# Spreading the gated merges of a hybrid mixer layer over its hg, attention and delta stages, with the next layer's modulation inside attention

## The chip, the cores and the metric

The kernel runs on one core of a Trainium2 chip. The metric is the device time of one execution in microseconds (us), all float32. Engines by their names in the rows: PE (TensorE matmuls; a float32 matmul leaves two records, so "x16" is eight matmuls), DVE (VectorE), ACT (ScalarE), POOL (GpSimd), SP (SyncE, which here only issues transfers; SPq, ACTq and POOLq are the issuing queues).

## The reference, cut to what matters

Two layers run over 256 context tokens and 512 latent tokens; layer 1 needs outputs for the latent tokens only. Per layer:

```
mod = silu(c) @ w_ada[l] + b_ada[l]            # 6*1024 columns; shift and scale before the mixer, the rest later
h = modulate(rmsnorm(x), shift, scale)
p = split_cols(h @ w_in)
ya, yb, yc, yd = retention(p), hgrn2(p), attention(p), gated_delta(p)     # 256 columns each
m = sum over n of sigmoid(h @ w_merge[n]) * (y[n] @ w_branch[n])          # w_merge[n]: 1024 x 1024
x = x + gate * rmsnorm(m @ w_out)
x = x + gate2 * rmsnorm(expert_choice_moe(modulate(rmsnorm(x), ...)))
```

## The kernel before, in words

Tokens come in tiles of 128: six in layer 0, the four latent ones in layer 1 (`out_tiles`). A layer runs one stage after the other: norm, projections of the retention (ret) and hg branches, ret stage, attention projection, hg stage, attention stage, delta projections, delta (gd) stage, merge stage, output projection, mixture of experts. Each engine has one program in this order, and engines meet only at semaphores.

**Weights** of everything up to the experts stream through `ring`, three slots of 2 MB (`Plan`, items and jobs; `stream_sp` on SP, line 455 on). An item is a 1024 x 512 piece of weights: of `w_ada` (12 per layer), `w_in`, `w_merge` (8 per layer: branch n, column half) or `w_out`. Item n lies in slot n % 3 and is loaded when the last job of item n-3 is done. "gdwork" is an item that nothing is loaded into: the delta stage works in its slot.

**A merge job** makes one tile's gated product for one branch n and one column half: eight matmuls of h against w_merge (the gate), a sigmoid on ACT, two matmuls of y[n] against w_branch, a product on DVE, and an add on POOL. Layer 0 has 48 such jobs, layer 1 has 32. Branches 0 and 1 (`EARLY`) run in the attention stage (`at_pe`, L1436 and L1442), one job in each of its 24 (16) steps; a step is one head of one tile: scores (L1452), row maximum and scaling (DVE L1375, L1376), exp (ACT L1408), transposes of the step before (L1460), products with v of the one before that (L1470). Their sum is kept in DRAM (`m_part`). Branches 2 and 3 (`LATE`) run in the merge stage (`merge_pe`, L2186 and L2189).

**Modulation.** A `w_ada` item is one `mod_mm` (eight matmuls into four groups of 32 rows, L575), an ACT copy (L598) and a `mod_turn` (four small matmuls, L583). Layer 0's twelve run before the first norm is finished; layer 1's twelve run in layer 0's delta stage, six of them between its score tiles.

**The hg stage** (`hg_pe`) has a step for each tile and direction, 12 in layer 0 and 8 in layer 1: sums (L1205), factors on ACT, DVE and POOL, scores (L1236, L1243) of the step before; in every second step also `own` (L1262, L878), which waits for DVE's L1111 and POOL's sum L1082, and the next tile's tail sums and transposes (L1215, L1225).

**The delta stage** (`gd_pe`): six score tiles (L1916 to L1924), their blocks stored to and loaded from DRAM by ACT's queue, a substitution of 31 steps on DVE (L1581, L1584) and two copies (L1702), 24 stores on SP (L1547), loads into gdwork (L1569), then the chain that starts with the matmuls L1955. POOL clears gdwork (L1636) before those loads.

Of the kernel before, what the change touches and what calls it, by code (L numbers as in the profile page):

```python
# [156 lines left out]
MOD_ITEMS = 6 * D // SLOTW  # L157


EARLY, LATE = (0, 1), (2, 3)  # L160


class Plan:
# [3 lines left out]
    def __init__(self):  # L167
# [3 lines left out]
        self.start, self.experts = [], []  # L171
        for L in range(DEPTH):
            self.start.append(len(self.items))
            if L == 0:
                self.modulation(0)
            for g in ("ret", "hg", "at", "gd"):
                for s, (c0, w) in enumerate(GROUP_SLOTS[g]):
                    self.item(L, g, s)
                    for j in proj_jobs(L, c0, w):
                        self.job(L, g, s, j)  # L180
                        self.proj_no[L, g, s, j] = self.proj
                        self.proj += 1
                    self.free(L, g, s)
                self.proj_end[L, g] = self.proj
                if g == "at":
                    self.merges(L, EARLY)
            if L + 1 < DEPTH:
                self.modulation(L + 1)
            self.item(L, "gdwork")
            self.merges(L, LATE)  # L190
            self.item(L, "out", 0)
            self.item(L, "out", 1)
# [5 lines left out]
            self.experts.append(len(self.items))  # L198

    def merges(self, L, branches):  # L200
        for n in branches:
            for half in range(2):
                self.item(L, "merge", n, half)
# [5 lines left out]
    def modulation(self, L):  # L209
        for c in range(MOD_ITEMS):  # L210
# [4 lines left out]
    def item(self, *key):  # L215
        self.item_no[key] = len(self.items)
        self.items.append(key)

# [22 lines left out]
    "hg_qx": 12, "hg_sums": 12, "hg_tail": 6, "hg_turn": 6, "hg_turn_evac": 6, "merge_sum": 36,  # L241
# [6 lines left out]
def build(nc, A, out):  # L248
    plan = Plan()
    ctx = ExitStack()  # L250
    with ctx:
# [43 lines left out]
        modraw = sb("modraw", [P, 96])  # L295
# [99 lines left out]
        def setup_sp(sp):  # L395
            for dst, src in load_list():
                sp.dma_start(dst, src).then_inc(sem("setup_loaded"), 16)

        def setup_pe(pe):
            pe.wait_ge(sem("setup_loaded"), 16 * N_SETUP)  # L400
# [41 lines left out]
        def slot_of(n):  # L442
            return n % RING

        def unloaded(n):

            return sum(m < n and slot_of(m) == slot_of(n) for m in (plan.item_no[L, "gdwork"] for L in range(DEPTH)))

        def loaded_value(n):
            return 16 * (n // RING + 1 - unloaded(n)) + 16 * EXPERTS * (n >= plan.start[1])  # L450

        def stream_sp(sp, L):

            for n in range(plan.start[L], plan.experts[L]):
                key = plan.items[n]
                if key[1] == "gdwork":
                    gd_store_sp(sp, L)
                    for i in range(2):
                        gd_load_sp(sp, L, i)
                    continue  # L460
                if L and n < plan.start[L] + 2:
                    sp.wait_ge(sem("down_jobs"), 2 * EXPERTS * (L - 1) + 2 * (EXPERTS - 2) + n - plan.start[L] + 1)
                elif L and n < plan.start[L] + 3:
                    sp.wait_ge(sem("up_jobs"), 2 * EXPERTS * (L - 1) + 2 * (EXPERTS - 1) + 1)
                elif n - RING == plan.item_no[L, "gdwork"]:
                    sp.wait_ge(sem("gd_fin"), before(L, "gd_fin") + 2 * NT)
                elif n >= RING:
                    sp.wait_ge(sem("jobs_done"), plan.item_free[n - RING])
                src = weight_ap(key)
                dst = ring[:, slot_of(n), 0:src.shape[1], 0:src.shape[2]]  # L470
                sp.dma_start(dst, src).then_inc(sem(f"slot{slot_of(n)}_loaded"), 16)
                if key == (L, "merge", 1, 0):
                    for r in range(4):
                        load_branch(sp, L, r // 2, r % 2)
                elif key == (L, "merge", 2, 1):
                    for i in range(2, NT):
                        gd_load_sp(sp, L, i)
                    for half in range(2):
                        load_branch(sp, L, 2, half)
                elif key[1:3] == ("merge", 3):  # L480
                    load_branch(sp, L, 3, key[3])

        def w_branch(n, half):

            home = regC if n == 1 else T
            return home[:, D * half:D * half + D].rearrange("p (k c) -> p k c", k=2)

        def load_branch(sp, L, n, half):
            if n in EARLY:
                sp.wait_ge(sem("yT"), ended("yT", L, "hg") + 1)  # L490
            elif n == 2:
                sp.wait_ge(sem("yT"), ended("yT", L, "gd") + 1)
            else:
                sp.wait_ge(sem("jobs_done"), plan.job_no[L, "branch", n - 1, half, NT - 1])
            sp.dma_start(w_branch(n, half), A["w_branch"][L, n].rearrange("(k p) n -> p k n", p=P)[:, :, SLOTW * half:SLOTW * half + SLOTW]).then_inc(sem(f"branch{2 * (n == 1) + half}_loaded"), 16)

        def moe_slot(L, m):

            m %= MOE_RING
            if m < RING:  # L500
                return ring[:, slot_of(plan.experts[L] + m)].rearrange("p k c -> p (k c)").rearrange("p (k n) -> p k n", k=4)
# [3 lines left out]
        def moe_sem(L, m):  # L505

            m %= MOE_RING
            return sem(f"slot{slot_of(plan.experts[L] + m)}_loaded" if m < RING else f"moe{m}_loaded")

        def moe_loads(L, m):  # L510

            m %= MOE_RING
            n = plan.experts[L] + m
            return 16 * EXPERTS * L + (16 * (n // RING - unloaded(n)) if m < RING else 0)

        def moe_sp(sp, L):
# [5 lines left out]
            n0, jobs = plan.experts[L], 2 * EXPERTS * L  # L522
            sp.wait_ge(sem("jobs_done"), plan.item_free[n0 - 3])
            load(0, gate, 0, 0)
            sp.wait_ge(sem("jobs_done"), plan.item_free[n0 - 2])
            load(1, gate, 0, 1)
            sp.wait_ge(sem("jobs_done"), plan.item_free[n0 - 1])
# [26 lines left out]
        def branch_loads(L, n):  # L554

            return 16 * (L + 1 if n == 1 else 3 * L + {0: 1, 2: 2, 3: 3}[n])
# [9 lines left out]
        MODP = yT[:, 7, TOK - SLOTW:TOK]  # L566

        def mod_mm(pe, L, c):

            w = wait_item(pe, L, "ada", c)  # L570
            if L or c:
                pe.wait_ge(sem("mod_evac"), MOD_ITEMS * L + c)
            for k in range(KB):
                g = 32 * (k % 4)
                ins = nc.tensor.matmul(psum[g:g + 32, 0, :], csil[:, k, :], w[:, k, :], start=(k < 4), stop=(k >= 4))  # L575
            ins.then_inc(sem("jobs_done"), 1)

        def mod_turn(pe, L, c):

            pe.wait_ge(sem("mod_evac"), MOD_ITEMS * L + c + 1)  # L580
            for f in range(4):
                o = 2 * (4 * c + f)
                ins = nc.tensor.matmul(psum[:, 1, o:o + 2], MODP[:, P * f:P * f + P], tab("sel")[:, 0:2], start=True, stop=True)  # L583
            ins.then_inc(sem("mod_turned"), 1)

        def mod_pe(pe, L):
            pe.wait_ge(sem("vecs_ready"), 5)
            for c in range(MOD_ITEMS):
# [3 lines left out]
            mod_turn(pe, L, MOD_ITEMS - 1)  # L592

        def mod_evac(act, L, c):
            act.wait_ge(sem("jobs_done"), plan.job_no[L, "ada", c])
            if L or c:
                act.wait_ge(sem("mod_turned"), MOD_ITEMS * L + c)
            nc.scalar.activation(MODP, ps(0), ACT.Copy).then_inc(sem("mod_evac"), 1)  # L598

        def mod_keep(act, L):  # L600
            act.wait_ge(sem("mod_turned"), MOD_ITEMS * (L + 1))
            if L:
                act.wait_ge(sem("mod_ready"), L)
            nc.scalar.activation(modraw[:, :], ps(1, 96), ACT.Copy).then_inc(sem("mod_raw"), 1)

        def mod_act(act, L):
            for c in range(MOD_ITEMS):
                mod_evac(act, L, c)
            mod_keep(act, L)

        def mod_dve(dve, L):
# [2093 lines left out]
```

## Time and profile before

| | us |
|---|---|
| median of 3 runs (lowest to highest) | 3883.45 (3882.29 to 3883.64) |
| the profiled execution | 3888.08 |
| its span, first to last instruction | 3886.3 |
| PE busy | 3196.1 (82%) |
| weight loads of PE (beside the matmuls) | 1620.5 (42%) |
| DVE, ACT, POOL busy | 839.2, 794.5, 585.3 |

The chain of work that ended last lies 70% on PE, 11% on transfers, 7% on DVE, 5% on ACT. Where the stages begin, in us from the span's start (layer 0 / layer 1): first projections 102 / 2178, hg stage 379 / 2432, attention stage 523 / 2548, delta projections 800 / 2745, score tiles 912 / 2848, merge stage 1180 / 3074, output projection 1416 / 3234, experts 1567 / 3347.

To read the rows: a timeline row is start, duration, engine, line, operation, out<-in, size, count, and in brackets how long the engine had been idle and who released it. A row of the stage table is from:to and its length, then busy us of PE, PE's weight loads, DVE, ACT and POOL with counts, the granted clock of PE (1.00 is the upper level, 2.4 GHz, 0.50 the lower, 1.2 GHz), the busy share of the DMA engines, GB/s.

### The profile page before, as it was taken

What the parts mean: (1) busy time and instruction counts of PE and PEld (TensorE: products, weight loads), DVE (VectorE), ACT (ScalarE), POOL (GpSimd) and SP (SyncE); (2) the same over time, 40 slices, a digit from 0 to 9 for tenths busy, and PEclk for the clock granted to TensorE, in tenths of its full rate; (3) what the DMA queues carried; (4) which work ended last, traced back from release to release, by engine and by line L of the source; (5) the groups of instructions that cost most, each with busy time, mean ns of one, the idle gap of its engine ahead of it and who ended that gap; (6) DMA issues with size and microseconds to landing.
All of it is one profiled execution on the core that took longest, in us unless ns stands there. A gap on an engine that the chain in (4) does not pass through costs nothing.

```text
span 3886.3 us, 40957 instructions
## 1 busy us (share of the span) xinstructions
PE 3196.1 (82%) x17118; PEld 1620.5 (42%) x17118; DVE 839.2 (22%) x1871; ACT 794.5 (20%) x1331; POOL 585.3 (15%) x852
## 2 busy tenths in 40 slices
PE   5997879996588995899998696789936898677774
PEld 2454545563473442333333354455626544222221
DVE  1003432223431014110110203422262201300001
ACT  2103333323111024000000303333231204000001
POOL 0010320102112100121221010410022210111111
PEclk8998789998779987999999898799977798799998
DMA  9111000115303104899998110011003221799997
GB/s 373 37 46 41 2 22 33 44 61 194 115 6 125 49 27 168 300 389 385 385 386 306 77 54 28 23 44 42 24 17 77 77 76 73 294 404 395 404 403 273
DMA packets 234476, 609.86 MB, mean 157 GB/s; under 512 B 47724, under 2 KB 56768, under 8 KB 234208
## 3 DMA queue, kind: packets, MB, share of 16 engines
q1 hardware_dynamic: 199328, 543.23, 36.5%
q0 software_dynamic: 21184, 61.48, 5.1%
q10 hardware_dynamic: 13824, 3.15, 0.4%
q8 instruction: 103, 1.69, 0.2%
q14 instruction: 37, 0.30, 0.0%
HBM read 571.65 MB, written 36.18 MB: 156 GB/s over the span
## 4 chain that ended last, share of the span: by engine, by line
PE 70%; DMA 11%; DVE 7%; ACT 5%; SPq 3%; issue 2%; POOL 1%; ACTq 0%; DVEq 0%; POOLq 0%
PE psum L2334 16%; PE psum L721 12%; DMA ring<-w_exp_down 7%; PE psum L1436 7%; PE psum L2186 7%; PE psum L2218 4%; PE psum L717 3%; SPq L519 2%; PE psum L2189 2%; PE psum L1442 2%; PE psum L1452 1%; PE psum L1205 1%; PE psum L1470 1%; PE psum L1999 1%; DMA ring<-w_ada 1%
## 5 line engine op out<-in xcount | busy, mean ns | idle before, releaser
L2334 PE MATMUL psum<-ring,regA 128*32 128x256 f32 (+1 forms) x3072 | 453.3, 502 | 59.5 <-DMA ring<-w_exp_up 36.6
L721 PE MATMUL psum<-ring,hy 128*128 128x512 f32 (+3 forms) x1312 | 472.0, 523 | 23.4 <-ACT regA L754 20.1
L2334 PE MATMUL psum<-hy,regA 128*32 128x256 f32 (+1 forms) x3072 | 444.0, 495 | 55.7 <-DMA hy<-w_exp_gate 29.5
L721 PEld LDWEIGHTS psum<-ring,hy 128*128 128x128 f32 x1312 | 253.6, 196 | 239.7 <-issue 200.2
L2334 PEld LDWEIGHTS psum<-hy,regA 128*32 128x32 f32 (+1 forms) x3072 | 151.8, 124 | 345.7 <-issue 255.3
L2334 PEld LDWEIGHTS psum<-ring,regA 128*32 128x32 f32 (+1 forms) x3072 | 150.7, 125 | 343.1 <-issue 229.8
L1436 PE MATMUL psum<-ring,hy 128*128 128x512 f32 x640 | 283.4, 596 | 0.0
L2186 PE MATMUL psum<-ring,hy 128*128 128x512 f32 x640 | 281.2, 592 | 0.0
L2186 PEld LDWEIGHTS psum<-ring,hy 128*128 128x128 f32 x640 | 121.6, 190 | 153.0 <-issue 153.0
L1436 PEld LDWEIGHTS psum<-ring,hy 128*128 128x128 f32 x640 | 118.6, 190 | 134.5 <-issue 134.5
L2430 DVE TENSOR_TENSOR regA<-regA,psum 128x512 f32<-128x512 f32 (+1 forms) x48 | 27.3, 596 | 600.7 <-PE psum L2334 600.7
L2218 PE MATMUL psum<-ring,hy 128*128 128x512 f32 x320 | 142.4, 605 | 0.0
L717 PE MATMUL psum<-hy,ring 128*128 128x512 f32 (+1 forms) x352 | 118.2, 495 | 0.0
L2454 ACT ACTIVATE regA<-psum 128x512 f32<-128x512 f32 (+1 forms) x48 | 23.5, 527 | 401.0 <-PE psum L2334 401.0
L2144 DVE TENSOR_TENSOR regB<-regB,psum 128x512 f32<-128x512 f32 x40 | 27.5, 688 | 352.4 <-PE psum L2189 300.0
L1955 PE MATMUL psum<-ring,regB 32*32 32x32 f32 x384 | 14.7, 227 | 104.9 <-DMA ring<-gd_invT 91.4
L2472 ACT ACTIVATE regA<-psum,T 128x512 f32<-128x512 f32 (+1 forms) x48 | 27.8, 613 | 330.7 <-PE psum L2334 330.7
L1317 POOL TENSOR_TENSOR regB<-regB,cq 128x512 f32<-128x512 f32 x20 | 25.3, 1264 | 462.7 <-DVE cq L1364 462.7
L2096 POOL TENSOR_TENSOR regA<-regA,regB 128x512 f32<-128x512 f32 x40 | 50.5, 1263 | 290.8 <-DVE regB L2144 290.8
L2218 PEld LDWEIGHTS psum<-ring,hy 128*128 128x128 f32 x320 | 61.7, 195 | 75.1 <-issue 75.1
L717 PEld LDWEIGHTS psum<-hy,ring 128*128 128x128 f32 x352 | 66.9, 190 | 50.5 <-issue 45.0
L2114 ACT ACTIVATE regB<-psum 128x512 f32<-128x512 f32 x40 | 23.9, 597 | 313.4 <-PE psum L2186 313.4
(424 smaller groups left out, 3966.7 us busy)
## 6 DMA issues: line engine op xcount, KB each, us to landing
hy<-w_exp_gate SPq DMA_DIRECT2D x60, 2048.0 KB, 13.4
ring<-w_exp_down SPq DMA_DIRECT2D x60, 2048.0 KB, 11.9
ring<-w_exp_up SPq DMA_DIRECT2D x32, 2048.0 KB, 12.1
hy<-w_exp_up SPq DMA_DIRECT2D x32, 2048.0 KB, 15.9
ring<-w_ada SPq DMA_DIRECT2D x24, 2048.0 KB, 11.0
ring<-w_merge SPq DMA_DIRECT2D x16, 2048.0 KB, 8.4
ring<-w_in SPq DMA_DIRECT2D x12, 2048.0 KB, 8.7
ring<-w_out SPq DMA_DIRECT2D x4, 2048.0 KB, 8.9
```

What stands on the lines that cost most here:

```text
L519: sp.dma_start(moe_slot(L, m), moe_weight_ap(name, L, e, hf)).then_inc(moe_sem(L, m), 16)
L717: ins = nc.tensor.matmul(ps(n % 2, toks.stop - toks.start), wt[:, k, P * f:P * f + P], hT[:, k, toks], start=(k == 0), stop=(k == KB - 1))
L721: ins = nc.tensor.matmul(psum[:, n % 2, a:b], hT[:, k, tok_tile(j)], wt[:, k, a:b], start=(k == 0), stop=(k == KB - 1))
L1205: ins = nc.tensor.matmul(ps(2 + pair), HZ[:, i, 256 * d + P * pair:256 * d + P * pair + P], sums[d], start=True, stop=True)
L1436: ins = nc.tensor.matmul(ps(6), hT[:, k, tok_tile(i)], wm[:, k, :], start=(k == 0), stop=(k == KB - 1))
L1442: ins = nc.tensor.matmul(ps(7), yT[:, 2 * n + k, tok_tile(i)], wb[:, k, :], start=(k == 0), stop=(k == 1))
L1452: ins = nc.tensor.matmul(psum[:, b + k0 // 512, 0:k1 - k0], QT[rows, h % 2, tok_tile(i)], KT[rows, k0:k1], start=True, stop=True)
L2096: nc.gpsimd.tensor_tensor(cols, cols, MP[r % 2], ALU.add).then_inc(sem("merge_sum"), 1)
L2186: ins = nc.tensor.matmul(ps(r % 2), hT[:, k, tok_tile(i)], wm[:, k, :], start=(k == 0), stop=(k == KB - 1))
L2189: ins = nc.tensor.matmul(ps(2 + r % 2), yT[:, 2 * n + k, tok_tile(i)], wb[:, k, :], start=(k == 0), stop=(k == 1))
L2218: ins = nc.tensor.matmul(ps(b + half), mT[:, k, tok_tile(i)], wt[half][:, k, :], start=(k == 0), stop=(k == KB - 1))
L2334: ins = nc.tensor.matmul(psum[cn * g:cn * g + cn, bank + j, 0:width], x[:, 4 * hf + k, c0:c0 + cn], w[:, k, width * g:width * g + width], ...
```

## The change

- Layer 0's modulation comes in two parts: the four items that the first norm needs (`MOD_HEAD`) stay ahead of it; the other eight go one each into the first eight projection slots of layer 0 (`mod_mm` behind the third job of the slot, `mod_turn` behind the fifth).
- Merge branch 0 moves into the hg stage, one job a step; branch 1 stays in the attention stage, in every second step; branch 2 moves into the delta stage, all its jobs behind the score tiles; branch 3 stays in the merge stage.
- The next layer's 12 modulation items move from the delta stage into the other steps of layer 0's attention stage, all through one slot of the ring.
- Sums: SP stores branch 0's products to `m_part`, loads them back (`M_early`) after the hg stage for branch 1's adds, and branch 2's products are added to `m_part` in DRAM by an accumulating transfer that POOL issues. Gate and product buffers of the hg and delta stages, and the branch weights used there, lie in the ring slots "hgwork" and "gdwork". The plan now names the slot of each item.
- In the hg stage gate and branch share one PSUM bank, and the backward keys are transposed in a step of their own (`turn_back`).

```diff
-EARLY, LATE = (0, 1), (2, 3)
+IN_HG, IN_AT, IN_GD, LATE = (0,), (1,), (2,), (3,)
+MOD_HEAD = 2 * D // SLOTW
@@ proj_pe
+                    if c and at == 2:
+                        mod_mm(pe, L, c)
+                    elif c and at == 4:
+                        mod_turn(pe, L, c)
@@ hg_pe
+            def gate(r):
+                n, half, i = merge_keys(L, IN_HG)[r]
+                wm = wait_item(pe, L, "merge", n, half)
+                if r:
+                    pe.wait_ge(sem("merge_prod"), merge_before(L) + r)
+                for k in range(KB):
+                    ins = nc.tensor.matmul(ps(1), hT[:, k, tok_tile(i)], wm[:, k, :], start=(k == 0), stop=(k == KB - 1))
+                ins.then_inc(sem("jobs_done"), 1)
...
+            tail_and_turn(steps[0][0])
             for n in range(len(steps) + 1):
                 if n < len(steps):
                     sums_of(n)
+                    gate(n)
+                    if n % 2 == 1:
+                        turn_back(steps[n][0])
                 if n >= 1:
                     score(n - 1)
                     if n % 2 == 0:
                         own(steps[n - 1][0])
-                if n == 0:
-                    pe.wait_ge(sem("proj_evac"), plan.proj_end[L, "at"])
-                    tail_and_turn(steps[0][0])
-                elif n % 2 == 1 and n < len(steps) - 1:
+                if n < len(steps):
+                    branch(n)
+                if n % 2 == 1 and n < len(steps) - 1:
                     tail_and_turn(steps[n + 1][0])
@@ hg_act, in each step behind the exps
+                act.wait_ge(sem("jobs_done"), plan.job_no[(L, "merge") + merge_keys(L, IN_HG)[n]])
+                if n >= 2:
+                    act.wait_ge(sem("merge_prod"), merge_before(L) + n - 1)
+                nc.scalar.activation(work_views(L, "hgwork")[0][n % 2], ps(1), ACT.Sigmoid).then_inc(sem("merge_gate"), 1)
@@ at_pe
-                if m < len(steps):
-                    merge_job(m)
+                if m < len(steps) and m % 2 == 0:
+                    merge_job(*at_keys(L)[m // 2])
+                    if m and L + 1 < DEPTH:
+                        mod_turn(pe, L + 1, m // 2 - 1)
+                elif m < len(steps) and L + 1 < DEPTH:
+                    mod_mm(pe, L + 1, m // 2)
@@ gd_pe, behind the score tiles
-                if i < mods:
-                    mod_mm(pe, L + 1, i)
-                    mod_turn(pe, L + 1, i)
-            for c in range(NT, mods):
-                mod_mm(pe, L + 1, c)
-                mod_turn(pe, L + 1, c)
+            for k in range(len(jobs)):
+                merge_job(k)
@@ gd_dve
+            def product(k):
+                r, (n, half, i) = jobs[k]
+                ME, MP = work_views(L, "gdwork")
+                dve.wait_ge(sem("merge_gate"), merge_before(L) + r + 1)
+                dve.wait_ge(sem("jobs_done"), plan.job_no[L, "branch", n, half, i])
+                if k >= 2:
+                    dve.wait_ge(sem(f"prod_added{k % 2}"), prod_moved(L, k - 2))
+                nc.vector.tensor_tensor(MP[k % 2], ME[r % 2], ps(1), ALU.mult).then_inc(sem("merge_prod"), 1)
             dve.wait_ge(sem("gd_zeroed"), 2 * L + 1)
+            for k in range(3):
+                product(k)
             dve.wait_ge(sem("gd_blocks_loaded"), 16 * 2 * NT * (L + 1))
-            gd_substitute_dve()
+            gd_substitute_dve({2 + 3 * q: k for q, k in enumerate(range(3, len(jobs)))}, product)
@@ gd_act
+            gate(0)
             store_blocks(NT - 1)
+            gate(1)
+            load_blocks(NT - 2)
+            gate(2)
+            load_blocks(NT - 1)
+            for k in range(3, len(jobs)):
+                gate(k)
@@ gd_pool
-            pool.wait_ge(sem("jobs_done"), plan.item_free[plan.item_no[L, "gdwork"] - RING])
+            for k in range(len(jobs)):
+                add_product(k)
+            pool.wait_ge(sem("jobs_done"), plan.job_no[(L, "branch") + jobs[-1][1]])
+            for parity in range(2):
+                pool.wait_ge(sem(f"prod_added{parity}"), prod_moved(L, len(jobs) - 2 + parity))
             nc.gpsimd.memset(gd_work(L)[:, 0:3072], 0.0).then_inc(sem("gd_zeroed"), 1)
```

## Rows read from the trace of the kernel before

**Rows 1.** Busy time by stage: start-up, and layer 0's attention stage.

```profile
37.00:102.00 65.00, 46.74 (x309) 23.63 (x306) 9.37 (x32) 15.33 (x36) 0.00 (x0) 0.84 0.99 384
...
523.00:800.00 277.00, 275.88 (x897) 138.80 (x898) 58.61 (x109) 95.21 (x121) 18.52 (x18) 1.00 0.10 37
```

**Rows 2.** Timeline of PE at start-up: modulation items, the last turn.

```profile
39.00 1.92 PE L575 MATMUL psum<-ring,csil 128*32 128x512 f32 x16 [0.84 <-ACT hy L598]
40.86 1.05 PE L583 MATMUL psum<-cst,hy 128*128 128x2 f32 x8
...
44.60 1.05 PE L583 MATMUL psum<-cst,hy 128*128 128x2 f32 x8
...
90.19 1.05 PE L583 MATMUL psum<-cst,hy 128*128 128x2 f32 x8 [0.75 <-ACT hy L598]
```

**Rows 3.** Chain that ended last: first and last of layer 0's 24 late gates.

```profile
1190.58 6.87 PE psum L2186 x16
...
1387.99 6.87 PE psum L2186 x16
```

**Rows 4.** Timeline of PE in layer 0's hg stage.

```profile
385.48 3.50 PE L1205 MATMUL psum<-cst,regB 128*128 128x512 f32 x4 [3.69 <-ACT regA L1185]
...
399.11 1.97 PE L1262 MATMUL psum<-regB,T 128*128 128x64 f32 x8 [2.26 <-POOL T L1082]
...
402.06 3.74 PE L1205 MATMUL psum<-cst,regB 128*128 128x512 f32 x4
...
409.57 1.88 PE L1205 MATMUL psum<-cst,regB 128*128 128x512 f32 x4
...
415.93 1.97 PE L1262 MATMUL psum<-regB,T 128*128 128x64 f32 x8 [2.26 <-POOL T L1082]
...
451.69 1.97 PE L1262 MATMUL psum<-regB,T 128*128 128x64 f32 x8 [4.08 <-POOL T L1082]
```

**Rows 5.** Timeline of PE in attention: context steps' gates, latent steps' scores.

```profile
543.55 7.08 PE L1436 MATMUL psum<-ring,hy 128*128 128x512 f32 x16
...
553.57 7.08 PE L1436 MATMUL psum<-ring,hy 128*128 128x512 f32 x16
...
685.70 1.56 PE L1452 MATMUL psum<-cq 64*128 64x512 f32 x4
...
697.91 1.55 PE L1452 MATMUL psum<-cq 64*128 64x512 f32 x4
```

**Rows 6.** Timeline of ACT in attention: the exp of a latent step.

```profile
700.68 0.90 ACT L1408 ACTIVATE regA<-psum,small 128x768 f32<-128x768 f32 x1 [2.48 <-DVE small L1376]
```

**Rows 7.** Timeline of PE in the delta stages: first scores, last, first matmuls behind the substitution.

```profile
911.67 3.78 PE L1916 MATMUL psum<-T,cst 128*128 128x512 f32 x4 [1.50 <-POOL T L1624]
...
1021.15 1.35 PE L1955 MATMUL psum<-ring,regB 32*32 32x32 f32 x32 [31.92 <-DMA ring<-gd_invT]
...
2848.30 3.78 PE L1916 MATMUL psum<-T,cst 128*128 128x512 f32 x4 [1.50 <-POOL T L1624]
...
2872.12 0.49 PE L1924 MATMUL psum<-regA 64*128 64x128 f32 x4
...
2934.68 1.35 PE L1955 MATMUL psum<-ring,regB 32*32 32x32 f32 x32 [57.68 <-DMA ring<-gd_invT]
```

**Rows 8.** Timeline of DVE in the delta stages: end of a substitution, and its inner steps.

```profile
1000.84 1.02 DVE L1702 COPY regB<-T 96x1024 f32<-96x1024 f32 x1
...
2896.66 0.41 DVE L1581 TENSOR_TENSOR regB<-T,regB 96x255 f32<-96x255 f32 x1
...
2911.14 0.28 DVE L1581 TENSOR_TENSOR regB<-T,regB 96x135 f32<-96x135 f32 x1
...
2914.34 1.02 DVE L1702 COPY regB<-T 96x1024 f32<-96x1024 f32 x1
```

**Rows 9.** Transfers of a merge item: issue queue, count, size, us to landing.

```profile
ring<-w_merge SPq DMA_DIRECT2D x16, 2048.0 KB, 8.4
```

**Rows 10.** Landing of the experts' accumulating transfers, issued by POOL.

```profile
DMA to landing us min/median/max: 3.6/8.0/12.1
```

More of the change, by code:

```diff
@@ L171, in __init__ @@
         self.start, self.experts = [], []
+        self.slot, self.prev, self.loads, self.order, self.moe_slots = [], [], [], list(range(RING)), []
         for L in range(DEPTH):
@@ L185, in __init__ @@
                 if g == "at":
-                    self.merges(L, EARLY)
-            if L + 1 < DEPTH:
-                self.modulation(L + 1)
+                    self.item(L, "hgwork")
+                    self.merges(L, IN_HG)
+                    self.attention_merges(L)
             self.item(L, "gdwork")
-            self.merges(L, LATE)
-            self.item(L, "out", 0)
-            self.item(L, "out", 1)
+            self.merges(L, IN_GD)
+            self.merges(L, LATE, [self.held(L, "merge", 2, half) for half in range(2)])
+            self.item(L, "out", 0, slot=self.held(L, "gdwork"))
+            self.item(L, "out", 1, slot=self.held(L, "merge", 3, 0))
             for i in out_tiles(L):
@@ L198, in __init__, with merges @@
             self.experts.append(len(self.items))
-    def merges(self, L, branches):
+            self.order = [self.held(L, *key) for key in (("merge", 3, 1), ("out", 0), ("out", 1))]
+            self.moe_slots.append(self.order)
+    def merges(self, L, branches, slots=(None, None)):
         for n in branches:
             for half in range(2):
-                self.item(L, "merge", n, half)
+                self.item(L, "merge", n, half, slot=slots[half])
                 for i in out_tiles(L):
@@ L207, in merges, with attention_merges, held, modulation @@
                 self.free(L, "merge", n, half)
-    def modulation(self, L):
-        for c in range(MOD_ITEMS):
+    def attention_merges(self, L):
+        gates, mods = self.held(L, "merge", 0, 0), self.held(L, "merge", 0, 1)
+        self.item(L, "merge", 1, 0, slot=gates)
+        self.item(L, "merge", 1, 1, slot=self.held(L, "hgwork"))
+        for r, (n, half, i) in enumerate(merge_keys(L, IN_AT)):
+            self.job(L, "merge", n, half, i)
+            self.job(L, "branch", n, half, i)
+            if L + 1 < DEPTH:
+                self.item(L + 1, "ada", r, slot=mods)
+                self.job(L + 1, "ada", r)
+                self.free(L + 1, "ada", r)
+            if i == out_tiles(L)[-1]:
+                self.free(L, "merge", n, half)
+        self.order = [gates, mods, self.held(L, "hgwork")]
+    def held(self, *key):
+        return self.slot[self.item_no[key]]
+    def modulation(self, L, first, end):
+        for c in range(first, end):
             self.item(L, "ada", c)
@@ L213, in modulation, with item @@
             self.free(L, "ada", c)
-    def item(self, *key):
+    def item(self, *key, slot=None):
+        if slot is None:
+            slot = self.order[0]
+        self.order = [q for q in self.order if q != slot] + [slot]
+        before = [n for n in range(len(self.items)) if self.slot[n] == slot]
         self.item_no[key] = len(self.items)
         self.items.append(key)
+        self.slot.append(slot)
+        self.prev.append(before[-1] if before else None)
+        self.loads.append((self.loads[before[-1]] if before else 0) + (key[1] not in ("hgwork", "gdwork")))
     def job(self, *key):
@@ L459, in stream_sp @@
                         gd_load_sp(sp, L, i)
[L460 to L475, printed above, removed]
+                    later.add(load_now(sp, L, "merge", 3, 1))
                     for i in range(2, NT):
```

410 lines of the change are left out of this document (281 added, 129 removed).

## The prediction

> **What bounds the kernel now.** I read the stage table first. In start-up the 16 DMA engines are 99% busy while PE has gaps: twelve modulation items stream in ahead of the first norm. In layer 0's attention stage PE is busy 275.9 of 277 us at the upper clock, and the DMA engines 10% [rows 1]. The chain of waits shows the merge stage as an unbroken row of gates, one job each (1387.99 - 1190.58)/23 = 8.58 us [rows 3]. So layer 0's 48 merge jobs, all in attention and merge stages, cost 8.58 us each, and layer 1's 32 too. Then the timelines of the stages that receive work. The hg stage is not idle: from one `own` to the next, two steps, pass 415.93 - 399.11 = 16.8 us, and PE stands still for 2.26 of them, waiting for POOL's sum; a part of the rest runs at the lower clock, as the same four records take 3.74 and then 1.88 us [rows 4]. The delta stage does have a hole: PE waits 31.9 us in layer 0 and 57.7 us in layer 1 for the blocks that DVE's substitution makes [rows 7]. The question is how much of each moved job falls into real idleness.
>
> **Start-up: -44, and +23 for it.** With four items ahead of the norm the last turn that it waits for follows the turn at 44.60 by one copy and its own matmuls, near 46.5, where it now is at 90.19 [rows 2]: 43.7 us less, since all that follows hangs on it. The first projection item is then issued behind the fourth modulation item and is there in time. The eight items moved into the projections cost PE 1.86 us from `mod_mm` to turn and about 1 us for the turn [rows 2], 2.9 each, on a path that PE bounds: 8 x 2.9 = +23. Their copies run on ACT beside it. Their loads have at least 10 us of projections in front of them, against 8.4 us of landing [rows 9]; if that cover is short by 1 or 2 us at each, it costs up to 10.
>
> **hg stage: +103 and +65.** Each step gets a gate and a branch, 8.58 us of PE. What of it is hidden? Only PE's idle time that isn't behind the moved matmuls. The 2.26 us before `own` stays: gate(n) is issued ahead of score(n-1), and POOL's sum comes after that score. So steady steps pay the full 8.58. Hidden are the irregular gaps: 3.69 us at the first step and 4.08 - 2.26 = 1.8 us at the one with attention's norm [rows 4], and some 2 us at the last score. Against them, in layer 0 the weights of the first gate take the slot of the attention projection and can only be loaded behind its last job, 378.4; they land 8.4 us later plus the wait for their semaphore [rows 9], where PE would ask for them at 382: +5, and +3 for a first gate that starts at the lower clock. 12 x 8.58 - 7.5 + 8 = +103.5 in layer 0. In layer 1 slot and weights are free early: 8 x 8.58 - 4 = +65. ACT now alternates between exp and sigmoid in each step, so two table loads a step; ACT has over 8 us of slack a step, and PE asks for its factors only a gate later: 0. The products on DVE and SP's 256 KB stores lie beside 14 to 17 us steps: 0. Bounds: per pair of steps between -3 (below) and +4 (a new wait of 2 us a step).
>
> **Attention: -63 and -66.** Layer 0 loses 12 of its jobs, -103, and gets twelve modulation items, 12 x 2.9 = +35. In the steps without a job PE still has scores, transposes, products and `mod_mm`: 10.03 - 8.58 = 1.45 us of its own in context steps (543.55 to 553.57) [rows 5] and 12.21 - 8.58 = 3.63 in latent ones (685.70 to 697.91) [rows 5], plus 2.9. The chain scores, maximum, exp takes 700.68 - 697.91 = 2.77 us to the exp and 0.9 + 0.2 through it, 3.9 [rows 5, 6]; with `mod_mm` and turn PE has 4.3 to 6.5 and stays the bound. The items all pass one slot: load 8.4 us [rows 9] against 12 us between two of them; hidden. At the stage's start the 3 MB of `M_early` and the branch weights stand on SP ahead of the first item; at the 384 GB/s of start-up [rows 1] that is 16 us of traffic, and the first `mod_mm` comes about 4 us too early, with some lower clock: +5. The six `M_early` issues themselves end as the first branch matmuls are due: 0 to 3. Sum -63. In layer 1 there is no modulation: the free steps take 3.9 us, the chain and not PE, in place of 12.21: 8 x -8.3 = -66.
>
> **Delta stage: +44 and +45.** Without modulation between them the score tiles go at layer 1's pace, 2872.6 - 2848.30 = 24.3 us [rows 7], a little more for masks on POOL: layer 0 ends them at 911.67 + 25.8 = 937.5. Then come the jobs, 12 x 8.58 = 103 us, longer than the hole. DVE does products 0 to 2 before the substitution, and one in every third step from step 2: the substitution is chained to PE's jobs. Three inner steps are about 4 us, less than a job, so the last product (k = 11, step 26) comes at 937.5 + 103 + 0.8 = 1041.3, the steps 26 to 30 take 2914.34 - 2911.14 = 3.2 us [rows 8], and from the end of the substitution to the first L1955 pass 1021.15 - 1000.84 = 20.3 us of copies, stores and loads [rows 7, 8]: 1064.8, so +43.7. Layer 1: 2872.6 + 68.7 + 0.8 = 2942.1 for product 7 at step 14; steps 14 to 30 take 2914.34 - 2896.66 = 17.7 [rows 8]; end 2959.8 against 2914.3: +45.4. The block stores and loads that now stand behind ACT's gates 0 and 2 end near 28 us behind the score tiles, when product 2 is just done: 0 to 2. POOL clears gdwork behind the last add; it needs adds and 2.7 us of clearing within 3.2 + 15 us from the last product: hidden if an add lands within 15 us.
>
> **Merge stage: -103 and -69.** It loses 12 and 8 jobs of a full PE. Rows, loads of M and the experts' first weights keep their place, with 103 (34) us of jobs still over them: 0.
>
> **Sum.** -44 + 23 + 103.5 + 65 - 63 - 66 + 43.7 + 45.4 - 103 - 68.7 = -64, from 3888.08 of the profiled execution: 3824. The median of the runs lies 4.6 us lower: **3819**. So the 24 (16) jobs moved into the hg and delta stages give back two thirds of what they leave behind.
>
> **Rivals.**
> *The clock in the hg stage* (0.17). The gates may keep PE at its upper level through `own` and the sums behind it. For it: those matmuls run at half speed now (3.74 against 1.88 us), and a dense gate shortly before is new. Against it: the gap of 2.26 us and the small score matmuls just before remain. Price: 1.9 us on the sums (then the branch) and about 1 on `own`, 3 us in each of 10 pairs, -30: 3789.
> *New waits where PE now alternates* (0.15): one bank for gate and branch in the hg stage makes PE, ACT and DVE take turns (gate, sigmoid, branch, product, next gate); between them stand a score (2.4 us) and the sums (1.9), against 0.7 us each for sigmoid and product, but ACT and DVE serve other waits first. 2 us a step in 20 steps: +40, 3859.
> *The accumulating transfers* (0.05) end on the slower side. Product k waits for the add of k-2. The nearest rows, the experts' adds, land in 3.6 to 12.1 us, 8.0 in the middle [rows 10]. From 16 us on (two jobs, 17.2, less a product) it decides, half a microsecond a job for each over 16 jobs, and one more for the clearing in layer 0: 9 us for each. At 23 us the gain is gone, at 28 us the time is 3927.
> Here a rule speaks against the change. POOL issues these adds while DVE computes on two SBUF inputs. The Trainium skill ("SBUF — State Buffer", SBUF: two separate sides) says that such a DVE instruction and GpSimd lock each other out of a shared port pair, and that GpSimd, which writes the descriptors of its transfers itself, can be kept from writing them. No row here shows an issue under a busy DVE. By that rule each add would wait up to the 4 us of inner steps between two products, an estimate from rows 8, so 12 instead of 8 us, still under 16: the sum stays, and the rule moves the chance from 0.03 to 0.05.
> *The change does less than it says* (0.03): within 0.2% if PE's moved jobs find no idle time anywhere and start-up is refilled: 3884.
>
> **How the numbers follow.** Forecast 0.60, with its own range 3800 to 3840. Range 3778 to 3860: it takes in the clock case and the one of new waits, and leaves out the adds and the tails. 0.2% (8 us) is about what can be told from no change. Faster: 0.60 + 0.17 + 0.14 = 0.91; within: 0.03; slower: 0.06.
>
> **What would show it.** First projection near 58 us. hg: `own` to `own` near 34 us, the 2.26 us wait still there, the matmuls behind it slow. Attention, layer 1: free steps 3.9 us. Delta: PE full for 103 (69) us behind the score tiles, DVE waiting for PE between inner steps, the first L1955 in layer 0 some 153 us behind the first score (110 before). Wrong if the adds land late, if hg pairs are far from 34, or if the gates run at the lower clock.

## The result and the profile after

The changed kernel takes 3817.25 us (median of 4 runs, 3811.12 to 3825.20) against 3883.55 before: a ratio of 0.983, 95% interval 0.981 to 0.9849. Timed a second time for the study it gave 0.985 (0.9831 to 0.9869). The forecast was 3819. Its profiled execution took 3819.41 us, with a span of 3817.6 against 3886.3, so 68.7 us of span went. First the page's busy times:

```profile
PE 3182.9 (83%) x17118; PEld 1619.2 (42%) x17118; DVE 834.1 (22%) x1872; ACT 792.2 (21%) x1345; POOL 571.3 (15%) x852
```

PE's busy time fell by 13 us and the span by 69: most of the gain is idle time of PE that now carries work. The line numbers are those of the new file: gate, branch, sums and `own` of the hg stage are L1395, L1403, L1360 and L1439; attention's scores, gate and branch L1641, L1626 and L1631; the delta stage's gate, branch, product and add L2143, L2148, L1911 and L1826; the first product behind the substitution L2200 (L1955 before); the late gate L2430.

Stage by stage, from the same marks in PE's timeline of both kernels (us):

| stage | forecast | measured |
|---|---|---|
| start-up, to the first projection | -44 | 101.73 to 62.22: -39.5 |
| first six moved items, in the projections ahead of hg | +17.4 (2.9 each) | +18.6 |
| hg stage, layer 0 / 1 | +103.5 / +65 | +100.8 / +61.8 |
| attention with the delta projections, layer 0 (two items within) / 1 | -57 (-63 + 5.8) / -66 | -59.1 / -60.8 |
| delta stage, first score to L2200 (L1955 before), layer 0 / 1 | +43.7 / +45.4 | +45.1 / +44.8 |
| the chain behind it up to the merge stage's row products, same PE instructions | 0 / 0 | -4.2 / -3.7 |
| merge stage, from its first gate, layer 0 / 1 | -103 / -68.7 | -103.8 / -68.1 |

The measured column adds up to -68.1 us of the span, the forecast to -64. The start of layer 0's hg stage in the timeline of SP's queue, and then the stage in PE's, which answers to [rows 4]:

```profile
357.50 0.99 SPq L562 DMA_DIRECT2D ring<-w_merge  x2
```

```profile
365.13 8.83 PE L1395 MATMUL psum<-ring,hy 128*128 128x512 f32 x16 [3.57 <-DMA ring<-w_merge]
...
437.88 1.97 PE L1439 MATMUL psum<-regB,T 128*128 128x64 f32 x8 [2.26 <-POOL T L1219]
439.78 1.12 PE L1013 MATMUL psum<-regB,regA 128*64 128x64 f32 x16
440.84 3.76 PE L1403 MATMUL psum<-ring,hy 128*128 128x512 f32 x4
444.41 1.90 PE L1360 MATMUL psum<-cst,regB 128*128 128x512 f32 x4
446.15 7.03 PE L1395 MATMUL psum<-ring,hy 128*128 128x512 f32 x16
...
455.54 1.99 PE L1403 MATMUL psum<-ring,hy 128*128 128x512 f32 x4
...
471.89 0.69 PE L1439 MATMUL psum<-regB,T 128*128 128x64 f32 x2 [2.26 <-POOL T L1219]
```

From `own` to `own` pass 471.89 - 437.88 = 34.0 us, as forecast. The wait for POOL's sum is still 2.26 us, and the branch behind it takes 3.76 us where the other one of the pair takes 1.99: it runs at the lower of the clock's two levels. The first gate waits 3.57 us for weights that SP could issue only behind the last projection.

The delta stage of layer 0, in PE's timeline, then DVE's, then POOL's; it answers to [rows 7] and [rows 8]:

```profile
1060.79 1.88 PE L2148 MATMUL psum<-ring,hy 128*128 128x512 f32 x4
1062.50 0.82 PE L2185 MATMUL psum<-cst,regA 128*128 128x128 f32 x6
1087.00 1.35 PE L2200 MATMUL psum<-ring,regB 32*32 32x32 f32 x32 [23.68 <-DMA ring<-gd_invT]
```

```profile
985.51 0.69 DVE L1911 TENSOR_TENSOR ring<-ring,psum 128x512 f32<-128x512 f32 x1 [7.88 <-PE psum L2148]
...
1062.87 0.69 DVE L1911 TENSOR_TENSOR ring<-ring,psum 128x512 f32<-128x512 f32 x1 [4.90 <-PE psum L2148]
...
1066.68 1.03 DVE L1932 COPY regB<-T 96x1024 f32<-96x1024 f32 x1
```

```profile
977.93 0.89 POOL L1826 DMA_DIRECT2D m_part<-ring  x1 [6.94 <-DVE ring L1911]
986.49 0.85 POOL L1826 DMA_DIRECT2D m_part<-ring  x1 [7.68 <-DVE ring L1911]
...
1063.86 0.86 POOL L1826 DMA_DIRECT2D m_part<-ring  x1 [7.72 <-DVE ring L1911]
1068.18 3.08 POOL L1851 MEMSET ring<- 128x3072 f32 x1 [3.46 <-DMA m_part<-ring]
```

DVE waits 4.9 us for PE ahead of the last product and ends the substitution 3.8 us behind it; PE then stands for 23.7 us. The hole is still there, only later, and in layer 1 the same row of L2200 shows 38.19 us: the jobs fill a part of it, but they also push its far end. That is why these stages give back 45 us each; in layer 0 that is 103 us of jobs less the modulation that left the stage.

### The profile page after: what moved, and what is told of

Its sections match the earlier page's. It is cut to its first block, busy times and chain, and to the rows that moved or that the text cites. A ratio compares the mean times of both kernels' runs of the same rounds, so it can differ in the third digit from the quotient of the medians.

```text
span 3817.6 us, 41090 instructions
## 1 busy us (share of the span) xinstructions
PE 3182.9 (83%) x17118; PEld 1619.2 (42%) x17118; DVE 834.1 (22%) x1872; ACT 792.2 (21%) x1345; POOL 571.3 (15%) x852
## 4 chain that ended last, share of the span: by engine, by line
PE 71%; DMA 11%; DVE 6%; ACT 5%; SPq 3%; POOL 2%; issue 2%; DVEq 0%; ACTq 0%; POOLq 0%
PE psum L2578 16%; PE psum L845 12%; DMA ring<-w_exp_down 7%; PE psum L2462 4%; PE psum L2143 4%; PE psum L2430 4%; PE psum L1626 4%; PE psum L1395 3%; PE psum L841 3%; SPq L622 2%; PE psum L1641 1%; PE psum L691 1%; PE psum L1403 1%; PE psum L1659 1%; PE psum L2148 1%
## 5 line engine op out<-in xcount | busy, mean ns | idle before, releaser
L1395 PE MATMUL psum<-ring,hy 128*128 128x512 f32 x320 | 142.4, 599 | 3.6 <-DMA ring<-w_merge 3.6
L1626 PE MATMUL psum<-ring,hy 128*128 128x512 f32 x320 | 144.9, 606 | 0.0
L2143 PE MATMUL psum<-ring,hy 128*128 128x512 f32 x320 | 140.8, 593 | 0.0
L2430 PE MATMUL psum<-ring,hy 128*128 128x512 f32 x320 | 140.6, 592 | 0.0
L2716 ACT ACTIVATE regA<-psum,T 128x512 f32<-128x512 f32 (+1 forms) x48 | 27.8, 613 | 330.0 <-PE psum L2578 330.0
L1395 PEld LDWEIGHTS psum<-ring,hy 128*128 128x128 f32 x320 | 61.4, 192 | 81.5 <-issue 77.1
L2430 PEld LDWEIGHTS psum<-ring,hy 128*128 128x128 f32 x320 | 60.9, 190 | 76.4 <-issue 76.4
L2143 PEld LDWEIGHTS psum<-ring,hy 128*128 128x128 f32 x320 | 60.7, 190 | 75.7 <-issue 75.5
L1626 PEld LDWEIGHTS psum<-ring,hy 128*128 128x128 f32 x320 | 60.7, 195 | 69.3 <-issue 69.3
L2677 DVE COPY regA<-psum 128x512 f32<-128x512 f32 x32 | 22.1, 691 | 304.6 <-PE psum L2560 304.6
```

The source lines that it names most:

```text
L1395: ins = nc.tensor.matmul(ps(1), hT[:, k, tok_tile(i)], wm[:, k, :], start=(k == 0), stop=(k == KB - 1))
L1626: ins = nc.tensor.matmul(ps(6), hT[:, k, tok_tile(i)], wm[:, k, :], start=(k == 0), stop=(k == KB - 1))
L2143: ins = nc.tensor.matmul(ps(0), hT[:, q, tok_tile(i)], wm[:, q, :], start=(q == 0), stop=(q == KB - 1))
L2430: ins = nc.tensor.matmul(ps(r % 2), hT[:, k, tok_tile(i)], wm[:, k, :], start=(k == 0), stop=(k == KB - 1))
```

## The experiments

All start from the changed kernel. Its two measurements, 0.983 and 0.985, have the mean 0.984; a gain below is a ratio's distance from that, times 3880 us; the ratios' intervals leave 8 to 12 us either way. "..." marks what a code cut leaves out. Where a stage is compared, both times are of profiled executions.

**Half gates in the hg stage**, to ask whether PE or the hand-over of one bank sets the pace.

```
in hg_pe, gate():
-                for k in range(KB):
+                for k in range(KB // 2):
...
```

> Base is the changed kernel (3817.25 us). Only edit: each gate of the hg stage takes 4 of its 8 blocks of matmuls, so half of the gate's product is left out (20 gates in the two layers). My theory: PE pays for every matmul moved into this stage, so a gate shortened by 4 x 0.86 = 3.43 us gives all of it back: two steps shrink from 34.0 to 27.1 us and the time falls by 20 x 3.43 = 69 us, to 3749. Rival, new waits: if the one bank that PE, ACT and DVE pass round set the pace, the pair would shrink by clearly less than 6.9 us, by 2 to 4, and the time would fall by 20 to 40 us.

Measured: 3756.44 us, ratio 0.9666 (0.9638 to 0.9694), -68 us. The pairs of layer 0 shrank from 34.0 to 27.1 us, and the two stages by 41.4 and 24.1 us, where 12 and 8 half gates are 41.2 and 27.4. PE pays for nearly every matmul moved here; the rival of new waits falls for the steady pairs. In layer 1 the last pair stayed at 24.5 us (24.0 with whole gates): there the branch now waits 2.25 us for ACT's sigmoid.

**Half gates in the delta stage.**

```
in gd_pe, merge_job():
-                for q in range(KB):
+                for q in range(KB // 2):
...
```

> Base is the changed kernel. Only edit: each of the 20 gates of the delta stage's jobs takes 4 of its 8 blocks of matmuls; the other half of that product is left out. My theory: PE's jobs set the pace of this stretch, the jobs come every 5.15 us instead of 8.58, and the substitution, chained to them, ends earlier by up to 9 (layer 0, last product at step 26) and 5 jobs' savings until its own 32.4 us decide: about -31 us in layer 0 and -17 in layer 1, and some us more where the jobs themselves start the chain: 3817 - 48 = 3769, between 3750 and 3785. Rival, accumulating transfers or DVE set the pace: a job would stay over 7 us long and the time would fall by less than 20 us.

Measured: 3750.31 us, ratio 0.9663 (0.964 to 0.9686), -69 us. From the first job to L2200 pass 86.3 us instead of 127.6 in layer 0 and 80.0 instead of 107.8 in layer 1: 41.3 and 27.8, about 12 and 8 times 3.43. My 48 us were too few, since I counted only the 9 and 5 jobs whose products lie inside the substitution. It starts behind products 0 to 2, so their three jobs count as well, and even with jobs of 5.15 us it stays chained to all of them. The row of PE shows the pace, 985.23 - 980.08:

```profile
980.08 3.60 PE L2143 MATMUL psum<-ring,hy 128*128 128x512 f32 x8
983.51 1.88 PE L2148 MATMUL psum<-ring,hy 128*128 128x512 f32 x4
985.23 3.60 PE L2143 MATMUL psum<-ring,hy 128*128 128x512 f32 x8
```

**Modulation undivided.**

```
-MOD_HEAD = 2 * D // SLOTW
+MOD_HEAD = MOD_ITEMS
...
```

The lines left out only adapt the waits: DVE now makes all of layer 0's modulation vectors at start-up, and none in the delta stage.

> Base is the changed kernel. Edit: layer 0's modulation is undivided again, all twelve items ahead of the first norm, none beside the projections. My theory: the first projection moves from 62.2 back to 101.7 us, +39.5, and the ret, hg and attention projections lose their eight items, -8 x 2.9 = -23 (the six in the first three groups took 18.6 by the traces): +16 to +18 us, 3834. Rival, the loads of the items beside the projections cost more than PE's share of them (PE waiting for weights): the loss would be smaller, +5 to +12 us. Rival, the start-up split gains nothing: within 3 us of the changed kernel.

Measured: 3823.58 us, ratio 0.9868 (0.9845 to 0.9891), +11 us, where I had +16 to +18; with these intervals that alone settles little. The stages of the profiles say more. Start-up gives +38.4 (first projection at 100.6), the six items -18.6. But the hg stage is 5.3 us shorter as well (240.3 for 245.6), and the stretch with the other two items 6.2: +8.3 by the first delta score. The 5.3 stand in the timelines of SP's queue and of PE: the first gate's weights are issued at 288.11, long before the last projection, and the gate no longer waits and is back at 7.03 us:

```profile
288.11 89.62 SPq L562 DMA_DIRECT2D ring<-w_merge  x2
```

```profile
379.55 1.88 PE L1360 MATMUL psum<-cst,regB 128*128 128x512 f32 x4
381.27 7.03 PE L1395 MATMUL psum<-ring,hy 128*128 128x512 f32 x16
```

With an item beside each slot of the attention projection the weight ring turns once more, so the first gate's weights come late. The moved items cost 24.8 us of PE and 5.3 of this wait; the forecast had the second as +8, in the hg stage.

**The branch product ahead of `own`**, so that it lies in the 2.26 us wait.

```
                     score(n - 1)
-                    if n % 2 == 0:
-                        own(steps[n - 1][0])
                 if n < len(steps):
                     branch(n)
+                if n >= 1 and n % 2 == 0:
+                    own(steps[n - 1][0])
```

> Base is the changed kernel. Edit: in the hg stage the branch product of step n is issued between the scores of step n-1 and the own product, and no longer behind own; nothing is left out. My theory: the branch's two matmuls fill PE's 2.26 us wait for POOL's sum. They take 0.9 to 1.9 us, so a pair shrinks by 1.9 at least (it ran at the lower clock behind own) if ACT's sigmoid is ready by then: 10 pairs, -19 us, 3798. If the smaller gap also keeps the clock at its upper level for own and the sums behind it, another 3 us a pair: 3768. Rival: ACT's sigmoid stands behind the three exps of the step and comes later than the scores, so PE waits for it instead: 0 to -5 us.

Measured: 3775.46 us, ratio 0.9738 (0.9719 to 0.9758), -40 us. A steady pair takes 29.2 us in both layers, 4.8 less in layer 0, and `own` waits 0.35 us behind it; the two stages are 23.9 and 13.7 us shorter. Filling the wait explains 1.9 of the 4.8.

**The same gap filled with idle work**, to separate the clock from the order.

```
             def own(i):
+                if i >= 1:
+                    pe.wait_ge(sem("hg_own_evac"), before(L, "hg_own_evac") + i)
+                for k in range(2 if i in out_tiles(L) else 0):
+                    nc.tensor.matmul(ps(4), hT[:, k, tok_tile(i)], hT[:, k, 0:512], start=True, stop=True)
```

> Base is the changed kernel, order unchanged. Edit: ahead of each own product of the hg stage PE issues two matmuls (128x512) whose result is overwritten by own; they serve nothing but to fill the 2.26 us in which PE waits for POOL's sum. Nothing is left out. In the run with the branch product there, two steps took 29.2 us instead of 34.0; 1.9 us of that is the branch in the gap, which this run doesn't have. My theory: the other 2.9 us are the clock, which no longer falls behind the gap, so two steps take 31.1 us, the granted clock of the stage is 1.00 instead of 0.90, and the time falls by 10 x 2.9 = 29 us, to about 3785. Rival, the clock has nothing to do with the gap and the order alone brought the 4.8 us: 34.0 us and no change, or up to 5 us more.

Measured: 3789.58 us, ratio 0.9764 (0.9737 to 0.979), -29 us. Pairs of 30.9 us. PE does more work and is done sooner. The stage rows of the changed kernel, of this run and of the run before it, in this order, with columns as in [rows 1]:

```profile
404.00:540.00 136.00, 127.02 (x792) 69.25 (x792) 35.62 (x61) 50.29 (x73) 25.58 (x41) 0.90 0.09 32
```

```profile
404.00:540.00 136.00, 134.62 (x892) 70.52 (x891) 36.86 (x63) 55.45 (x81) 28.49 (x45) 1.00 0.09 34
```

```profile
399.50:516.40 116.90, 115.48 (x792) 61.26 (x792) 35.36 (x61) 49.98 (x73) 25.74 (x41) 1.00 0.10 37
```

The third number from the right is the granted clock: 0.90, 1.00, 1.00. In the second and third run the 2.4 GHz level holds throughout. So filling the gap is enough to keep the clock up, with the branch product or with idle work; left open, behind the small score matmuls, it costs 34.0 - 30.9 = 3.1 us a pair on top of itself. Whether the gap would do so behind dense matmuls, no run shows.

**The substitution freed from the jobs.**

```
in gd_act:
-            gate(0)
             store_blocks(NT - 1)
-            gate(1)
             load_blocks(NT - 2)
-            gate(2)
             load_blocks(NT - 1)
-            for k in range(3, len(jobs)):
+            for k in range(len(jobs)):
                 gate(k)
in gd_dve:
-            for k in range(3):
-                product(k)
...
-            gd_substitute_dve({2 + 3 * q: k for q, k in enumerate(range(3, len(jobs)))}, product)
+            gd_substitute_dve({4: 0, 12: 1, 19: 2, 27: 3}, product)
...
             nc.vector.memset(stat[:, 59:60], 0.0).then_inc(sem("gd_ut_ready"), 1)
+            for k in range(4, len(jobs)):
+                product(k)
```

> Base is the changed kernel. Edit in the delta stage, nothing left out: ACT issues the last block store and the last two block loads ahead of all gates, DVE starts the substitution as soon as the blocks are loaded, takes products 0 to 3 at inner steps 4, 12, 19 and 27 and the others behind the copies. My theory: the substitution was chained to PE's jobs through the products, so it now ends near 1002 instead of 1066.7 us in layer 0 and near 2873 instead of 2917 in layer 1; what is late next is the clearing of the work slot behind the last add (last product 1063.6, add 4 us, clearing 3 us, loads 6 us). First delta product after the jobs 4 to 8 us earlier in layer 0, 18 to 22 us earlier in layer 1: 3817 - 27 = 3790. Rival: the end of the substitution was set by its own length and start, not by the products between: no change in either layer.

Measured: 3779.13 us, ratio 0.9748 (0.9735 to 0.9762), -36 us. The edit moves two things at once, ACT's transfers of the last blocks ahead of its gates and DVE's products behind the copies; the runs don't part them. From the first job to L2200 (here L2197) pass 117.5 us in layer 0 and 83.2 in layer 1, 10.1 and 24.6 less. Layer 1 on DVE, POOL and PE:

```profile
2856.42 1.05 DVE L1930 COPY regB<-T 96x1024 f32<-96x1024 f32 x1
...
2858.58 0.69 DVE L1911 TENSOR_TENSOR ring<-ring,psum 128x512 f32<-128x512 f32 x1
2864.96 0.69 DVE L1911 TENSOR_TENSOR ring<-ring,psum 128x512 f32<-128x512 f32 x1 [5.70 <-PE psum L2145]
...
2882.13 0.69 DVE L1911 TENSOR_TENSOR ring<-ring,psum 128x512 f32<-128x512 f32 x1 [7.89 <-PE psum L2145]
```

```profile
2883.11 0.86 POOL L1826 DMA_DIRECT2D m_part<-ring  x1 [7.73 <-DVE ring L1911]
2887.46 2.66 POOL L1851 MEMSET ring<- 128x3072 f32 x1 [3.49 <-DMA m_part<-ring]
```

```profile
2895.34 0.90 PE L2197 MATMUL psum<-ring,regB 32*32 32x32 f32 x20 [12.64 <-DMA ring<-gd_invT]
```

The copies now stand 25.7 us ahead of the last product, so the substitution is long done. What ends the wait is add, clearing and load, 13.2 us in a row behind that product (2882.13 to 2895.34). PE's wait fell to 12.6 us in both layers.

**Both moves together.**

> Base is the changed kernel. The branch product ahead of own in the hg stage, and the substitution freed from the jobs in the delta stage, together; nothing is left out. They lie in different stages, so the gains should add up: 3817 - 19 - 27 = 3771, and less than each theory gives alone only where one of them fails. Rival: PE's clock after the gaps takes part of it back, 3780 to 3795.

Measured: 3739.55 us, ratio 0.9648 (0.9632 to 0.9663), -74 us; the two alone give 40 + 36. Against the kernel before that is 3.5% where the change alone has 1.5 to 1.7.

**Plain transfers instead of adding ones.**

```
-                pool.dma_start(..., work_views(L, "gdwork")[1][k % 2],
-                               accum_op=ALU.add).then_inc(sem(f"prod_added{k % 2}"), 16)
+                pool.dma_start(..., work_views(L, "gdwork")[1][k % 2]).then_inc(sem(f"prod_added{k % 2}"), 16)
```

> Base is the changed kernel. Edit: the delta stage's transfers of products write instead of adding, so the sum over branches loses what stood there before; sizes, order and waits are the same. It measures the accumulating by itself. My theory: the add of product k has two jobs, 17.2 us, until it is waited for, and landed in 3.9 us; so landing without accumulating may be 2 to 3 us and the time stays within 3 us of 3817. Rival of the accumulating transfers: if they held DVE or the clearing back, the time falls by 5 us or more.

Measured: 3823.20 us, ratio 0.9854 (0.9837 to 0.9871): no gain. The rows of the 12 transfers of layer 0, the changed kernel's and then this run's:

```profile
L1826 POOL DMA_DIRECT2D m_part<-ring x12: 850/856/887, 970.1 to 1063.9; - x12
...
DMA to landing us min/median/max: 3.7/3.9/8.3
```

```profile
L1826 POOL DMA_DIRECT2D m_part<-ring x12: 540/540/568, 964.8 to 1058.5; - x12
...
DMA to landing us min/median/max: 2.2/2.3/7.4
```

Adding costs 0.3 us more to issue and 1.6 us more to land, for 256 KB. Both end far inside the 17.2 us that the job pattern leaves.

**The changed kernel again, and a filler ahead of the delta chain.** The filler is added to the version with both moves:

```
             turn(0)
+            for k in range(14):
+                nc.tensor.matmul(ps(4), hT[:, k % KB, tok_tile(NT - 1)], hT[:, k % KB, 0:512], start=True, stop=True)
             x32(0)
```

> The changed kernel once more, as the common reference of this study on this chip. Expected near 0.983 of the kernel before, some 3811 to 3817 us. The stretch from the first delta product behind the jobs to the row products, 154.6 us in layer 0 and 135.6 in layer 1 in its first profile, has the same instructions in all runs but took 148 to 160 and 125 to 138 us in them. My theory: it differs by PE's granted clock alone and will land anywhere in these ranges again. Rival: it is a property of each program, and comes out at 154.6 and 135.6 again within 0.5 us.

> Base is the kernel with both moves (branch product ahead of own, substitution freed from the jobs; 3739.55 us). Edit: behind the last job and the first transposes of the delta stage PE issues 14 matmuls (128x512, 12 us) whose result nobody reads, in the 12.8 us in which it waits for the inverse blocks. Nothing is left out. My theory: the chain that follows starts at the upper clock instead of 0.50 in its first 10 us, and 2 to 4 us of each layer's chain go: 3735. Bounds: the stretch up to the row products falls to the 148 and 125 us seen in other runs (-6 and -6, 3727). Rival: the chain's early part is bound by ACT and DVE and not by PE, so nothing changes (within 3 us); or the filler is in the way by up to 1 us a layer.

Measured: 3820.12 us (0.985, 0.9831 to 0.9869) and 3738.79 us (0.964, 0.962 to 0.966). The filler changes nothing that can be told from the 0.9648 without it. The clock ahead of the chain was 1.00 and is 0.61 in its first 10 us, against 0.50, but PE is busy 6.74 us of the 10 in both: in its first part the chain waits for ACT and DVE. The repeat answers the other question. From L2200 to the row products the same kernel took 154.6 and 135.6 us in one profile and 158.1 and 134.4 in the other, so the scatter is not a property of the program alone. Layer 0's chain in three kernels whose instructions here are the same, the changed one, the undivided modulation and the plain transfers:

```profile
1087.00:1241.57 154.57, 124.09 (x1347) 102.55 (x1347) 56.41 (x147) 28.07 (x74) 27.89 (x49) 0.76 0.12 30
```

```profile
1094.86:1243.14 148.28, 117.75 (x1346) 98.04 (x1347) 56.38 (x147) 28.09 (x74) 27.95 (x49) 0.81 0.12 32
```

```profile
1083.78:1243.26 159.48, 129.04 (x1346) 107.40 (x1347) 56.42 (x147) 28.09 (x74) 27.84 (x49) 0.74 0.12 30
```

DVE, ACT and POOL are busy for the same time to about 0.1 us; only PE's differs, with its clock, and by as much as the stretch does (6.3 and 5.0 us). This reaches into the experiments: the profile of the half gates in the delta stage is 71.8 us shorter than the changed kernel's, and 10.3 of these are layer 1's chain, 125.3 us instead of 135.6, while layer 0's took 3.6 more.

## Why the prediction held, and where it missed

**Start-up: 4.5 us short.** The step that failed is the one that put the last turn near 46.5 us, from rows of items at the upper clock (1.92 us each, [rows 2]). In the profile of the changed kernel they ran at the lower one. Its PE timeline, and that of the kernel with the branch ahead of `own`, whose start is the same:

```profile
39.42 3.64 PE L691 MATMUL psum<-ring,csil 128*32 128x512 f32 x16 [0.84 <-ACT hy L716]
...
50.71 1.05 PE L700 MATMUL psum<-cst,hy 128*128 128x2 f32 x8 [0.75 <-ACT hy L716]
...
62.22 8.35 PE L845 MATMUL psum<-ring,hy 128*128 128x512 f32 x15 [1.68 <-ACT hy L790]
```

```profile
38.52 1.92 PE L691 MATMUL psum<-ring,csil 128*32 128x512 f32 x16 [0.84 <-ACT hy L716]
...
45.92 1.05 PE L700 MATMUL psum<-cst,hy 128*128 128x2 f32 x8 [0.75 <-ACT hy L716]
...
57.37 13.12 PE L845 MATMUL psum<-ring,hy 128*128 128x512 f32 x26 [1.69 <-ACT hy L790]
```

Over the ten profiles with the divided modulation the first projection starts between 57.4 and 64.0 us; my 58 was the lower end. So the clock of these few rows is open from one execution to the next; no run shows what decides it.

**The moved items** were sized well (24.8 for 23), their second price, the late weights of the first gate, at 5.3 in place of 8.

**hg stage: right in mechanism.** Pairs of 34.0 us, the wait of 2.26 unchanged, the matmuls behind it slow. The terms were 3 us too high in each layer. The half gates show that the moved matmuls were not hidden. The clock rival didn't come true, but its price did: I had 3 us a pair, and filling the gap brought 3.1.

**Attention.** Layer 0 came out 2 us better than forecast, and its first `mod_mm` waited 3.37 us for weights where I had 4. In layer 1 the miss of 5 us sits in one place. The steady pairs take 16.04 us, the forecast's 12.21 + 3.9; the first takes 21.0, since behind its free step PE waits 1.46 us, runs the small matmuls behind that at the lower clock, and needs 8.98 us for the gate that takes 7.08 in a steady pair:

```profile
2581.06 2.84 PE L1641 MATMUL psum<-cq 64*128 64x512 f32 x4 [1.46 <-ACT regA L1592]
...
2587.62 8.98 PE L1626 MATMUL psum<-ring,hy 128*128 128x512 f32 x16
```

The step that failed is "8 x -8.3", which priced all pairs as steady ones. That the first pair's clock falls by this wait is read from the rows; no run fills it.

**Delta stage: right within 1.4 us** in both layers, and for its reason: the run that freed the substitution took 10 and 25 us out. **Merge stage:** -103.8 and -68.1, as the removed jobs cost. The 4 us behind L2200 in each layer, which I had at nothing, are of the size by which the clock moves that chain from one execution to the next.

**The whole.** The agreement to 2 us is partly luck: start-up and layer 1's attention missed by 4.5 and 5 us one way, the hg stages, layer 0's attention and the chain by 6, 2 and 8 us the other, and the changed kernel's own runs spread over 14 us. The forecast's "two thirds" also does not follow from its terms: 103.5 + 65 + 43.7 + 45.4 is three quarters of the 40 moved jobs at 8.58 us, and so are the measured 252.5 us.

**The adds** landed in 3.9 us, half of what the nearest rows had suggested. An issue while DVE computes on two SBUF inputs (986.49, 0.85 us) is no longer than one while it is idle (977.93, 0.89 us), and the two landed in 3.8 and 4.0 us. Beside the first, on DVE, run the substitution's inner steps:

```profile
986.36 0.19 DVE L1782 TENSOR_TENSOR regB<-T,regB 96x31 f32<-96x31 f32 x1 [0.17 <-DMA hy<-gd_blocks]
```

So the 4 us that I had worked out from the port rule are not there. The Trainium skill ("SBUF — State Buffer", Who interferes with whom) says that two SBUF inputs on DVE contend with a GpSimd instruction that reads SBUF, not with one that only writes it: tensor_tensor takes only the read side of the shared pair, while writing descriptors is inferred to need the write side. These rows agree with that. The prediction told the rule without this condition, and so applied it too widely.

## What to carry to other kernels

A hole on the engine that bounds the kernel is filled for free only by work that isn't itself in the way of what ends the hole. Here the filling moved the far end, so that layer 1's stage grew by 44.8 of the 68.7 us that its new jobs take, because another engine's chain took the new jobs' products in between; place such products where they are ready, or behind the chain. And a short wait of PE has a second price: look at the matmuls behind it, and if they take twice as long, put real work into the gap first.

## What the runs showed of the hardware

Idle work made the kernel faster: with two discarded matmuls in each 2.26 us gap, PE was busy 134.6 us of 136 instead of 127.0, the granted clock of layer 0's hg stage rose from 0.90 to 1.00 (over the same stretch of 136 us), and 29 us went. Filler where the chain is bound by others brought nothing. And one stretch of unchanged instructions takes 148 to 159 us, with no other difference in the rows than PE's clock (0.81 to 0.74), about as much as small edits elsewhere are worth: a stage can be compared between two profiles only together with its granted clock.
